# A one-core kernel of two transformer blocks: 512-column values, gate and up in one product, no masked block, another order in the first stage

### What is the reference?

```python
# first block: spatial gating | causal attention | convolution, one projection in, one out
h = rms_norm(x, pre_mix_g); z = h @ w_in
za, zb, zc = z[..., :512], z[..., 512:2048], z[..., 2048:]
ya = spatial_gating(gelu(za), ...)
q, k, v = split(zb, 3)                       # 8 heads of 64
# with 256 rows there is one block: s = q k / 8 - slope * (t - s), -inf where s > t
yb = moba_attention(q, k, v)
yc = conformer_conv(zc, ...)                 # a * sigmoid(g), 31 causal taps, group norm, silu
x = x + rms_norm(concat(ya, yb, yc) @ w_out, post_mix_g)
h, m = rms_norm(x, pre_x_g), rms_norm(mem, mem_g)
x = x + rms_norm(memory_cross_attention(h, m, w_xq, w_xkv, w_xo), post_x_g)
x = x + rms_norm(square(relu(rms_norm(x, pre_ffn_g) @ w_ff1)) @ w_ff2, post_ffn_g)
# second block, twice; the mixer is a differential attention, then a neighbourhood attention
x = x + 0.5 * rmsnorm(swiglu(rmsnorm(x, g0), wg1, wu1, wd1), g1)
x = x + rmsnorm(mixer(rmsnorm(x, g2)), g3)
x = x + 0.5 * rmsnorm(swiglu(rmsnorm(x, g4), wg2, wu2, wd2), g5)
```

### Which lines change?

It does five things. (1) The start: the first gain comes as one row that a product with ones spreads over 128 partitions, x's two tiles are waited for one by one, rows are scaled before they are turned, and the first chunk is split and multiplied in two halves; the memory's and the small loads are issued behind later chunks. (2) The values of the memory and of x are taken as 512 columns by four row tiles, where they were 256 columns by eight. (3) In the last block of each SwiGLU stage, which is 256 columns wide, gate and up share one chunk and one 512-column product. (4) In the first stage's attention the first 128 rows have scores, exponentials, transposes and weighing for 128 keys only, as the other 128 are masked. (5) The order: in the first stage u stands before the memory, the first scores stand in front of x's values (va0, vb0), and the splits of some attention steps move.

The diff, cut to its core:

```diff
-LAST_GLU = ("g5.0 T4 G5.0 g5.1 G5.1 s u5.0 H5.0 u5.1 H5.1 s da4.0 T5 db4.0 d5.0 ")
+LAST_GLU = ("ma5.0 T4 ma5.1 s mb5.0 G5.0 H5.0 mb5.1 G5.1 H5.1 s da4.0 T5 db4.0 d5.0 ")
...
-    "moba": ("g0 s a0 s mem s glu consts u0 s lambda taps0 w0 s gate_norm taps1 K0 s taps2 K1 s gate_scale taps3 K2 s "
-             "taps4 K3 s mix taps5 V0 s mix_raw taps6 V1 s taps7 V2 s V3 s conv_mean mix_out conv_sq q0 s conv_var "
-             "k0 s conv_root v0 " +
-             attention_pairs(4, {0: "||h|q1", 1: "||h l|k1", 2: "||h l|v1", 3: "||h l conv_out|o0", 4: "o1.0||h l|o1.1",
-                                 5: "||h l l|o3.0"}) +
+    "moba": ("g0 s a0 glu u0 mem s consts s lambda taps0 w0 s s gate_norm taps1 K0 s taps2 K1 s gate_scale taps3 K2 s "
+             "taps4 K3 s mix taps5 Va0 s mix_raw taps6 Vb0 s taps7 Va1 s Vb1 s conv_mean mix_out conv_sq q0 s conv_var "
+             "k0 s conv_root " +
+             attention_pairs(4, {0: "|||va0 s vb0", 1: "||h l|q1 k1", 2: "||h l|o0.0", 3: "||h l conv_out|o0.1", 4: "o1.0||h l|o1.1",
+                                 5: "||h l|o3.0"}) +
              "o2.0 post0 gain0 o3.1 o2.1a sq0 turna0 o2.1b post2 turnb0"),
     "cross": ("qa0.0 add1 s qb0.0 gain1 s sq1 rq0.0 qc0.0 turn1 qd0.0 tq0.0 rq1.0 qa0.1 s qb0.1 tq1.0 rq0.1 s qc0.1 "
...
-                                   3: "|||kd0.0 rk1.0 kd0.1 h tk1.0 rk1.1 l vc0.0 tk1.1 vc0.1", 4: "||h|vd0.0",
-                                   5: "||l|vd0.1 rv1", 6: "||h|o0.0", 7: "||l|o0.1", 8: "h||l|o1.0", 9: "h|||o1.1a",
-                                   10: "h|l||o1.1b", 11: "|l||o2.0a"}) +
+                                   3: "|||kd0.0 rk1.0 kd0.1 h tk1.0 rk1.1 l vc0.0 tk1.1 h vc0.1", 4: "||h l|vd0.0",
+                                   5: "||l|vd0.1 rv1", 6: "||h|o0.0", 7: "|||o0.1", 8: "l h|||o1.0", 9: "l||h|o1.1a",
+                                   10: "|||o1.1b", 11: "l|||o2.0a"}) +
...
+LANDED = [16 * sum(2 if CHUNKS[i][1] in ("ma", "mb") else 1 for i in range(c % NRAW, c + 1, NRAW)) for c in range(N_CHUNKS)]
...
+        def first_half(chunk, n):
+            return chunk.rearrange("p (k n) -> p k n", k=KT)[:, :, P * n:P * n + P]
...
+        def values_bank(word, t):
+            return ps[:, (2 if word.name[0] == "v" else 6 if word.digit else 4) + t, :]
...
+        def keys_of(kind, t):
+            return P if kind == "moba" and t == 0 else S
+        def turned_at(kind, kt, t):
+            return 256 * kt + t * P - (P if kind == "moba" and kt else 0)
...
+                    if name in VALUES:
+                        m, c0 = (w["w_xkv"][0], D) if name[0] == "V" else (w[w_in][0], at["v"])
+                        return [wcols(m, c0 + 512 * digit, 512, 4 * (name[1] == "b"), 4)], 4
...
+                if name[0] == "m":
+                    return [wcols(m, 512 * digit, 256, 4 * half, 4) for m in (wg, wu)], 4
...
-                sp.dma_start(x[:, t, :], w["x"][0, t * P:(t + 1) * P, :]).then_inc(x_in, 16)
-            sp.dma_start(tab[:, 0:P], table[:, 0:P]).then_inc(tab_in, 16)
-            load_pre_gain(0)
+                sp.dma_start(x[:, t, :], w["x"][0, t * P:(t + 1) * P, :]).then_inc(x_in[t], 16)
             for c, (kind, name, digit) in enumerate(CHUNKS):
                 at = STAGES.index(kind)
                 src, dims = source(kind, name, digit)
-                if c == 2:
+                if c == 3:
+                    load_mem()
+                if c == 4:
                     load_small()
                 if c == FIRST[at] + 6:
...
+            def split_first(n):
+                if n == 0:
+                    act.wait_ge(landed[0], 16)
+                ins = act.copy(first_half(hi_part(0), n), first_half(raw[:, 0, :], n))
+                ins.then_inc(first_hi, 1)
+                if n:
+                    next_chunk[0] = 1
...
+            def values_out(word):
+                dst = vv if word.name[0] == "v" else vm
+                for t in range(TT):
+                    act.wait_ge((half_used, used)[t], word.c + 1)
+                    act.copy(dst[:, t, 512 * word.digit:512 * word.digit + 512], values_bank(word, t)).then_inc(vm_evac, 1)
...
+            act.dma_start(first_gain, pre_gains[0]).then_inc(first_gain_in, 16)
+            act.dma_start(tab[:, 0:P], table[:, 0:P]).then_inc(ident_in, 16)
+            squares(0, x, lambda t, b: act.wait_ge(x_in[t], 16))
             for t in range(TT):
                 turned_hi(0, t, hT)
+                split_first(t)
+            split()
             split()
             squares(1, mem_rows, lambda t, b: act.wait_ge(mem_in, 16))
-            split()
             for kind in STAGES:
                 for word in WORDS[kind]:
                     if word.name in ("h", "s"):
...
-                dve.wait_ge(hi_done, c + 1)
+                dve.wait_ge(hi_done, c)
                 dve.tensor_tensor(lo_part(c), raw[:, c % NRAW, :], hi_part(c), ALU.subtract).then_inc(lo_done, 1)
+            def split_first(n):
+                dve.wait_ge(first_hi, n + 1)
+                dve.tensor_tensor(first_half(lo_part(0), n), first_half(raw[:, 0, :], n), first_half(hi_part(0), n),
+                                  ALU.subtract).then_inc(first_lo, 1)
+                if n:
+                    next_chunk[0] = 1
...
+            def first_rows(n, src, t):
                 k = TT * n + t
                 dve.wait_ge(r_pre, k + 1)
-                if n == 0:
-                    dve.wait_ge(tab_in, 16)
-                dve.tensor_scalar(diag[:, t, :], ident, rstd[:, k:k + 1], None, ALU.mult).then_inc(diag_set, 1)
+                if t == 0:
+                    if n == 0:
+                        dve.wait_ge(gain_rows, 1)
+                    else:
+                        dve.wait_ge(gains_in[1], 16)
+                        dve.wait_ge(turned, 4)
+                for b in range(2):
+                    half_row = slice(512 * b, 512 * b + 512)
+                    by = ps[:, b, :] if n == 0 else gain[:, 1, half_row]
+                    dve.scalar_tensor_tensor(t1[:, t, half_row], src[:, t, half_row], rstd[:, k:k + 1], by,
+                                             ALU.mult, ALU.mult).then_inc(normed, 1)
...
             for t in range(TT):
-                for b in range(2):
-                    gain_row(0, x, t, b)
-                diagonal(0, t)
+                first_rows(0, x, t)
+            for t in range(TT):
+                turned_lo(0, t, hT)
+            for n in range(2):
+                split_first(n)
+            split()
             split()
             for t in range(TT):
-                turned_lo(0, t, hT)
-            split()
-            for t in range(TT):
-                for b in range(2):
-                    gain_row(1, mem_rows, t, b)
-                diagonal(1, t)
-            split()
+                first_rows(1, mem_rows, t)
             def conv_taps(k0, k1):
                 for k in range(k0, k1):
...
-                if n < 2:
-                    pe.wait_ge(diag_set, TT * n + t + 1)
                 for b in halves:
                     pe.wait_ge(normed, 2 * (TT * n + t) + b + 1)
                     for k in range(4):
                         rows_in, to = t1[:, t, P * (4 * b + k):P * (4 * b + k) + P], turn_bank(n, t, b)[:, k * P:(k + 1) * P]
-                        if n < 2:
-                            ins = pe.matmul(to, rows_in, diag[:, t, :], start=True, stop=True)
-                        else:
-                            ins = pe.transpose(to, rows_in, ident)
+                        ins = pe.transpose(to, rows_in, ident)
                     ins.then_inc(turned, 1)
...
-                    rows = slice(64 * (head % 2), 64 * (head % 2) + 64)
-                    return pe.matmul(o[:, 256 * t:256 * t + 256], qT[rows, head // 2, t * P:(t + 1) * P],
-                                     kT[rows, head // 2, :], start=True, stop=True)
+                    rows, keys = slice(64 * (head % 2), 64 * (head % 2) + 64), keys_of(kind, t)
+                    return pe.matmul(o[:, 256 * t:256 * t + keys], qT[rows, head // 2, t * P:(t + 1) * P],
...
-                        for t in range(TT):
-                            ins = pe.transpose(ps[:, PT_BANK, 256 * kt + t * P:256 * kt + (t + 1) * P],
+                        for t in range(kt if kind == "moba" else 0, TT):
+                            ins = pe.transpose(ps[:, PT_BANK, turned_at(kind, kt, t):turned_at(kind, kt, t) + P],
                                                prob[:, b, 256 * t + kt * P:256 * t + (kt + 1) * P], ident)
...
+                    steps = [(0, S, 0, True, False), (0, S, 1, False, True)]
+                    if kind == "moba":
+                        steps = [(0, P, 0, True, True), (P, S, 0, True, False), (P, S, 1, False, True)]
+                    for i, (q0, q1, kt, first, last) in enumerate(steps):
                         for head in (2 * p, 2 * p + 1):
                             rows = slice(64 * (head % 2), 64 * (head % 2) + 64)
```

(128 more changed lines are left out.)

70 lines of the change are left out of this document (31 added, 39 removed).

### What does the profiler show before the change?

One profiled execution on the slowest core, in us unless ns is written; L12 is line 12 of the kernel. 1 busy time (PEld: TensorE's weight loads), 2 busy tenths in 40 slices (PEclk: granted clock), 3 DMA queues, 4 the chain that ended last, 5 costly groups with the idle time before them and its releaser, 6 DMA issues.

```text
span 1412.8 us, 17574 instructions
## 1 busy us (share of the span) xinstructions
PE 1382.2 (98%) x7129; PEld 1161.1 (82%) x7129; DVE 813.4 (58%) x900; ACT 703.6 (50%) x911; POOL 150.4 (11%) x254
## 2 busy tenths in 40 slices
PE   6999999999999999999999999999999999999996
PEld 6998788888888888887778888888888877888885
DVE  4986746655565444575775455654545556654542
ACT  5646655544455434465754434444334666644341
POOL 1000101111111111010111110021160100000000
PEclk9999999999999999999999999999999999999998
DMA  9854434765547665553347566586655634565530
GB/s 305 275 178 150 134 137 147 246 201 191 189 164 230 199 198 184 179 194 130 124 148 247 187 202 193 164 231 194 206 181 171 202 119 135 167 206 190 197 120 30
DMA packets 123421, 255.87 MB, mean 181 GB/s; under 512 B 6280, under 2 KB 36812, under 8 KB 123340
## 3 DMA queue, kind: packets, MB, share of 16 engines
q1 hardware_dynamic: 119244, 251.58, 55.0%
q0 software_dynamic: 4096, 3.15, 0.9%
HBM read 253.66 MB, written 1.05 MB: 180 GB/s over the span
## 4 chain that ended last, share of the span: by engine, by line
PE 95%; ACT 2%; DVE 1%; DMA 1%; issue 1%; POOL 0%; SPq 0%; DVEq 0%; POOLq 0%; ACTq 0%
PE ps L1162 27%; PE ps L1164 27%; PE ps L1163 27%; PE ps L1429 2%; PE ps L1150 1%; PE ps L1152 1%; PE ps L1151 1%; PE ps L1228 1%; PE ps L1191 1%; PE ps L1181 1%; PE ps L1268 1%; ACT w_hi L597 1%; DMA raw<-w_in 1%; PE ps L1398 1%; DVE w_lo L838 1%
## 5 line engine op out<-in xcount | busy, mean ns | idle before, releaser
L838 DVE TENSOR_TENSOR w_lo<-raw,w_hi 128x2048 fp32r<-128x2048 f32 x226 | 517.7, 2294 | 411.2 <-ACT w_hi L597 410.7
L597 ACT CAST w_hi<-raw 128x2048 fp32r<-128x2048 f32 x226 | 430.6, 1910 | 390.7 <-PE ps L1164 375.4
L1162 PE MATMUL ps<-w_hi,hT_hi 128*128 128x512 f32 (+1 forms) x1168 | 442.7, 379 | 0.0
L1164 PE MATMUL ps<-w_hi,hT_lo 128*128 128x512 f32 (+1 forms) x1168 | 436.7, 374 | 0.0
L1163 PE MATMUL ps<-w_lo,hT_hi 128*128 128x512 f32 (+1 forms) x1168 | 436.0, 373 | 0.0
L1162 PE MATMUL ps<-w_hi,yT_hi 128*128 128x512 f32 (+1 forms) x672 | 258.4, 384 | 0.7 <-DVE yT_lo L1073 0.7
L1164 PE MATMUL ps<-w_hi,yT_lo 128*128 128x512 f32 (+1 forms) x672 | 255.1, 380 | 0.0
L1163 PE MATMUL ps<-w_lo,yT_hi 128*128 128x512 f32 (+1 forms) x672 | 254.8, 379 | 0.0
L1164 PEld LDWEIGHTS ps<-w_hi,hT_lo 128*128 128x128 f32 x1168 | 219.9, 188 | 39.7
L1162 PEld LDWEIGHTS ps<-w_hi,hT_hi 128*128 128x128 f32 x1168 | 220.0, 188 | 38.5 <-issue 1.0
L1163 PEld LDWEIGHTS ps<-w_lo,hT_hi 128*128 128x128 f32 x1168 | 220.2, 189 | 36.6
(11 more groups left out here) (157 smaller groups left out, 1027.4 us busy)
## 6 DMA issues: line engine op xcount, KB each, us to landing
raw<-ffn_wg SPq DMA_DIRECT2D x44, 1024.0 KB, 5.5
raw<-ffn_wu SPq DMA_DIRECT2D x44, 1024.0 KB, 5.4
raw<-ffn_wd SPq DMA_DIRECT2D x44, 1024.0 KB, 5.3
raw<-w_ff SPq DMA_DIRECT2D x32, 1024.0 KB, 5.9
raw<-diff_w_in SPq DMA_DIRECT2D x12, 1024.0 KB, 5.2
raw<-na_w_in SPq DMA_DIRECT2D x12, 1024.0 KB, 5.1
raw<-w_in SPq DMA_DIRECT2D x10, 1024.0 KB, 6.1
raw<-w_xkv SPq DMA_DIRECT2D x8, 1024.0 KB, 11.4
```

The source lines that it names most:

```text
L597: act.copy(hi_part(c), raw[:, c % NRAW, :]).then_inc(hi_done, 1)
L838: dve.tensor_tensor(lo_part(c), raw[:, c % NRAW, :], hi_part(c), ALU.subtract).then_inc(lo_done, 1)
L1162: pe.matmul(o, hi, wh[:, i, cols], start=first and i == 0, stop=False)
L1164: ins = pe.matmul(o, lo, wh[:, i, cols], start=False, stop=last and i == len(tiles) - 1)
```

### What were the times without the change?

| | before |
|---|---|
| median of 3 runs | 1414.49 us (1414.4 to 1415.97) |
| the profiled execution: time, span | 1414.64 us, 1412.8 us |
| TensorE busy | 1382.2 us, 98% |
| VectorE busy | 813.4 us, 58% |
| ScalarE busy | 703.6 us, 50% |
| chain that ended last | PE 95%, ACT 2%, DVE 1%, DMA 1%, issue 1% |
| TensorE busy from 0 to 12, 12 to 1380, 1380 to 1413 us | 1.46, 1360.46, 20.26 us |
| HBM read | 253.66 MB, 180 GB/s over the span |

### Faster or slower?

The edit hardly moved the run time (-0.38%).

| | before | after |
|---|---|---|
| median (7 runs each) | 1414.53 us (1414.37 to 1415.97) | 1409.61 us (1408.02 to 1411.02) |
| ratio, 95% interval | | 0.9962 (0.9953 to 0.9972) |
| the profiled execution: time, span | 1414.64, 1412.8 us | 1408.95, 1407.2 us |
| TensorE busy | 1382.2 us | 1378.7 us |

What follows compares the result with a forecast made beforehand. TensorE was taken to bound the kernel almost everywhere, with VectorE setting the start's gain; 6.5 (start) + 0.7 (x's values) + 2.7 (gate and up) + 1.5 (masked quarter less filler) = 11.4 us saved, so 1403 us, range 1396 to 1408.

Steps and rivals of the forecast that it cites:

- The start: From the first gain to the convolution's mean: a quicker gain, single-pass turns and a halved chunk 0 take out 6.5 us.
- x's values: First stage's value products: 48 products of 512 columns replace 96 of 256, saving 0.7 us.
- the convolution's mean: First stage: VectorE sets when it starts, ending its taps at 87 us; TensorE alone would be there at 85.
- the masked quarter: First stage's attention: eight transposes and a quarter of scores and weighing left out, about 2.5 us of TensorE.
- The attention's filler: First attention: two steps keep only 2.7 us of output product against minimum, exponential and normalising; 1 us given back.
- the strongest rival: Late constants and one more split hold the mean at 95; attention and late gates cost more: 1418 us; slower 0.01.
- thin attention steps: Part of the 1418 us rival: with the late gate of each last block, they cost several microseconds more.
- The first projection: At the kernel's start: estimated to begin at 13.4 us, 5.3 earlier than 18.75.
- Gate and up in one product: Last block of four SwiGLU stages: 192 wide products replace 384 narrow ones, saving 2.7 us.

### Why was the prediction wrong?

Wrong in size: 11.4 us were forecast, 5 came.

- **The cause of the outcome.** By the convolution's mean TensorE was 5.7 us ahead of the kernel before, and at the end of the first stage 0.24 us. Between them it stood still for 6.2 us (0.77 before the first scores, 2.87 before x's values, 0.21 and 2.39 for the first attention's probabilities), where the kernel before stood still for 0.4; and the granted clock fell to the 1.2 GHz level during the second stall, so that the 48 products of x's values took 13.4 us and not 11.0. That is 8.2 us. Reckoned from what was saved (0.7 forecast at the values, 2.4 measured at the masked quarter) and from the stage's two lengths from the mean on (70.4 us before, 75.9 after), 8.6 were lost; 0.4 us stays without a name.
- **The step that failed: no term for the root.** The sum took 0.7 us for x's values as pure TensorE work. The diff gave them the banks where the convolution's variance lay, with a wait for its root, and left the root on ScalarE behind a copy, a cast of 1.90 us and a table load of 1.28 us. With the root moved ahead of the product k0 and the cast, and nothing else, the stall was gone and the kernel took 1406.2 us instead of 1409.6. The same root ended at about 111.1 us in the kernel before too, late in the same way, when nothing waited for it. Whether other banks for the values would have spared the wait was not tried.
- **The table load.** The Trainium skill, "ScalarE: Activation LUTs", section "What ACT_TABLE_LOAD costs", puts one at about 1283 ns, the same for every set; the trace agrees, with 1.28 us at the root, at the exponentials and at the Silu.
- **The clock was left out.** From its first projection to the end of the first stage TensorE had no wait over 0.4 us in the kernel before, and a granted clock of 1.00. A stall in the changed kernel costs more than its length: with useless products in the stall the values took 11.0 us, against 13.4 in the changed kernel's profile and 12.6 in a second profile of the same first stage. The Trainium skill, "TensorE: Matmul & The Clock Gate", section "HAM oscillation — how this bites in real kernels", tells of idle gaps between bursts of matmuls that send the engine back to the half rate; the trace agrees for the gap of 2.87 us, with 0.50 granted from 104 to 110.7 us, but not for every gap: those of 1.42 and 1.69 us had no fall behind them.
- **The attention's filler.** One microsecond was given back for attention steps with little product work to cover the waits of the softmax. It was 2.6 us of waits: 2.39 of them for a copy that stood behind the convolution's table load, two Silu and a cast on ScalarE. With these one step earlier TensorE waited 3.03 us, one step later 2.70. And such a wait can carry its clock: this one, or the one that took its place, came with 3.4 us at half in all four kernels that had the root's stall removed or filled, and in one of three that still had it.
- **The start was added up 0.3 us too high.** Its own terms put the last taps' end at 87.1 us, which is 6.15 before 93.25; the sum has 6.5. The mean started at 87.52, 5.7 earlier.
- **What held.** VectorE set the convolution's mean: with the constants forecast at 36.3 and the last taps to end at 87, they came at 36.7 and 87.4, and TensorE waited 1.69 us for them. So the strongest rival, that the constants would come as late as before and hold the mean at 95 us, did not happen; its thin attention steps did, in part. The first projection was forecast at 13.4 and started at 12.5. Gate and up in one product were to give 2.7 us and gave 2.4, 0.56 to 0.64 in each of four stages. The masked quarter was to save 2.5 us of TensorE and saved 2.4, by the distances between the starts of scores, transposes and weighing (12.06 us before, 9.66 after).
- **What was not in the sum.** The moved splits of the differential attention gave 2.9 us: they took VectorE's 2.29 us subtractions out of the way of the small ones that TensorE waits for. With the old order put back the stage took 121.2 us instead of 118.3 and the kernel 1412.3 us. They were in the diff and got no term, although the kernel before had the waits (1.13, 0.93 and 1.15 us for the low part) in its trace. Without them the kernel would have gained 2.3 us by the medians, 3.1 by the ratio. That the total came within a few microseconds of the forecast range is in part luck: this gain, which was not forecast, covers a third of the 8.6 us lost.

### What carries over to other kernels?

When a change brings one engine forward, list every wait that it will now reach earlier, and when its other side is ready; a result that was late without harm becomes a stall, above all where the change gives a product a bank that someone else still reads. On an engine that runs without gaps, reckon that a stall of some microseconds may bring a stretch at half clock behind it, and look for the next wait that takes over when one is removed. Price every line of a diff: here a reordering of splits gave about half of the gain.

### What did the hardware show beyond expectation?

- The half clock does not follow every stall, nor for the same time. In the eight profiles TensorE had eleven waits of 2.38 to 4.57 us after its clock had first risen, and at eight of them the granted clock fell to 0.50, twice for 6.8 us and six times for 3.4 us. By the 48 products of x's values the long fall cost 2.4 us and the short one 1.6. The same stall of 2.87 us was followed by 6.8 us in one profile and by 3.4 in another. The wait of about 2.39 us for the probabilities had no fall in these two profiles, and one of 3.4 us with the stall removed or filled; but with x's values ahead of the first scores there was a fall behind both, so the one does not shut out the other. The waits of 1.42 and 1.69 us at 50 and 86 us had none in any run.
- The clock rises at another moment in each execution, and the first projection can still meet the lower level. In the profile of the kernel with the root ahead of k0 its first eight products took

```profile
12.46 2.08 PE L1434 MATMUL ps<-hT_hi,w_hi 128*128 128x256 f32 x8 [0.89 <-ACT hT_hi L669]
```

- A product of 512 columns starts 0.2267 us after the one before and one of 256 columns 0.120. If each is a part in proportion to the columns and a fixed part, the fixed part is an estimated 0.013 us, so that halving the number of products at the same columns gives 6%, not more.
